# A two-layer decoder with eight experts on one core: expert columns loaded 2048 and 1536 wide, gate and up in the same four banks

## The chip, the cores and the metric

The kernel runs on one core of a Trainium2 chip. The metric is the device time of one execution in microseconds (us). TensorE (PE) multiplies, ScalarE (ACT) and VectorE (DVE) work elementwise, GpSimd (POOL) here mostly issues gathers and stores, and SyncE (SP) issues the weight loads. PSUM has eight banks of 128 x 512 float32, into which PE accumulates.

## The reference, cut to what matters

Layer 0 is attention and a dense SwiGLU, layer 1 a gated linear recurrence and then the part that the change touches, routed SwiGLU experts: 256 tokens, width 1024, hidden width 3584, 8 experts, 2 per token.

```python
def expert_block(args):
    xb, e = args
    return (jax.nn.silu(xb @ w_gate[e]) * (xb @ w_up[e])) @ w_down[e]
```

Everything is float32. An expert's three matrices are 14 MiB each, and all eight experts are read: 336 MiB of weights.

## The kernel before, in words

**Units.** All weights pass through the core in units of 1 MiB (128 partitions x 2048 float32). SP loads a unit into one of seven raw buffers (`RAW`, L408) once DVE has finished with the unit seven places earlier. A float32 product is made of products of rounded parts: ACT rounds the unit to `w_hi` in two halves (L802, L807), DVE subtracts to get `w_lo` in two halves (L1229, L1234), and PE multiplies. There are three split buffers (`SPL`), so ACT may begin unit u only when PE has finished unit u - 3. PE needs three matmuls for each 128 x 512 block (L1870 to L1872, `triple`), or two where an expert has at most 64 rows and both parts of its rows are packed into one operand (L1876, L1877, `pair`): 12 or 8 matmuls to a unit.

**Phases.** An expert needs 28 units of gate and up columns and 14 of down rows. A first stretch does gate and up of expert 0; then come seven phases of 42 units, each with the down units of one expert among the gate and up units of the next; last 14 down units alone. In a phase the 28 gate/up units are 14 pairs; behind each pair from the fourth on (`LAG` = 3) stands one down unit, and the last three down units stand at the end. Small (packed) and large experts alternate, so a phase is one of three kinds: large down with the next one's up packed (the first, fourth and sixth phase: "large-down"), packed down with large gate and up (second, fifth, seventh: "small-down"), and all large (third). Only the up half of a small expert is packed, its gate half is not.

**Banks before.** Gate columns go into banks 0 and 1 (`GATE`), up columns into banks 2 and 3 (`UP`), in stages of 1024 columns: two pairs of gate, two pairs of up, three times, and one narrow stage of 512 columns. ACT takes a finished gate bank through Silu into `H` (L1072), DVE multiplies the up bank into it (L1493); each frees its bank. Banks 4 and 5 (`TR`) take transposes of the previous expert's `H` blocks (L2083; ACT and DVE bring them to `h_hi` and `h_lo`, L1458, or in small phases L1466 and L1471), banks 6 and 7 the down product. In the seventh phase PE also transposes a one-hot matrix into bank 4, which ACT copies to `ST` (L1109). Near the end of the other phases PE transposes the rows gathered for the next expert into banks 1 and 3 (L2385), and DVE forms their low part (L1740).

**Order.** Every engine's order is written out by hand; engines meet at semaphores (`unit_done`, `lo_half`, `full`, `free` of a bank). ACT and DVE run a fixed number of units ahead: before a bank of a stage is taken, `split_to(units + SPL)` has them split the three units behind the stage's last one.

Of the kernel before, what the change touches and what calls it, by code (L numbers as in the profile page):

```python
# [18 lines left out]
TOK = P * TT  # L19
# [69 lines left out]
WIDE = 3  # L89
# [55 lines left out]
def build(nc, x, positions, g_mix, g_ffn, g_final, w_in_attn, w_out_attn, attn_sinks, w_in_rec,  # L145
# [3 lines left out]
    with ctx:  # L149
# [103 lines left out]
        ybuf = w_at(4608, D)  # L253
        y_hi = [t_lo[:, 4 * m:4 * m + 4, 0:CAP] for m in range(2)]
# [116 lines left out]
        FILLS = {GATE: 4, GATE + 1: 3 + 1, UP: 4, UP + 1: 3 + 1, TR: 4, TR + 1: 3, YB: 1, YB + 1: 1}  # L371
        FULLS = {GATE + 1: 1, UP + 1: 1, TR: 4, TR + 1: 3}
# [7 lines left out]
        Y_FREED, TR_FREED = (13, 14), 26  # L380
# [6 lines left out]
        def _(sp):  # L387
# [5 lines left out]
            def load(src, k):  # L393

                seen = n.step("unit")
                if k >= RAW:
                    sp.wait_ge(lo_done, n.at("unit", RAW))
                shape = src.shape
                dst = raw[:, k % RAW, :]
# [76 lines left out]
        def _(pool):  # L476
# [175 lines left out]
            pool.wait_ge(free[TR], TR_FREED)  # L652
# [96 lines left out]
        def _(act):  # L749
# [37 lines left out]
            def split_to(k):  # L787

                while n.count.get("half", 0) < 2 * k:
                    at = n.count["half"] = n.count.get("half", 0) + 1  # L790
                    u, r = (at + 1) // 2, ((at + 1) // 2 - 1) % RAW
                    if at % 2:
                        n.step("unit")
                        n.step(f"loaded{r}", 16)
# [253 lines left out]
            for m, b in enumerate((GATE + 1, UP + 1)):  # L1048
# [6 lines left out]
            def gather_hi(rows_t):  # L1055

                for m, b in enumerate((GATE + 1, UP + 1)):
# [4 lines left out]
            assert (n.count[f"fill{YB}"], n.count[f"fill{YB + 1}"]) == Y_FREED  # L1062
            start = U0 + GU

            def gate_rows(w, units):

                banks = 2 if w < WIDE else 1
                split_to(units + SPL)
                for m in range(banks):
                    b = 2 * w + m  # L1070
                    wait_units(units, GATE + m)
                    act.activation(H[:, 0, b * BLK:(b + 1) * BLK], bank[GATE + m][:],  # L1072
                                   ACT.Silu).then_inc(free[GATE + m], 1)
                    saw_product(UP + m)
# [21 lines left out]
            def phase(small, last=False):  # L1096

                for w in range(WIDE + 1):
                    if w == 0:
                        hidden(0, small)  # L1100
                        hidden(1, small)
                    elif w < WIDE:
                        hidden(2 * w, small)
                    gate_rows(w, start + behind_pair(4 * w + 1 if w < WIDE else 4 * w))
                    if w:
                        hidden(2 * w + 1 if w < WIDE else 2 * w, small)
                    if last and w == 1:
                        wait_full(TR)
                        act.activation(ST[:], bank[TR][:, 0:TOK], ACT.Copy).then_inc(free[TR], 1)  # L1109
# [4 lines left out]
                else:  # L1114
                    split_to(start + behind_pair(2 * FB - 1) + SPL)
                    act.wait_ge(unit_done, unit_at(start + behind_pair(2 * FB - 1)))
                    gather_hi(t_hi)
# [4 lines left out]
            for w in range(WIDE):  # L1122
                gate_rows(w, U0 + 8 * w + 4)
                if w == 1:
                    split_to(U0 + 16 + SPL)
                    wait_full(TR)
                    act.activation(token_f[:, 0:LAST_COL], bank[TR][:, 0:LAST_COL], ACT.Copy).then_inc(free[TR], 1)
                    assert n.count[f"fill{TR}"] == TR_FREED
            gate_rows(WIDE, U0 + 8 * WIDE + 2)
            gather_hi(t_lo)  # L1130
# [6 lines left out]
            with act.Fori(0, before) as i:  # L1137
                n.enter(i, dict(ROUND, **{f"loaded{r}": 16 * FFN_UNITS // RAW for r in range(RAW)}, stored=16))
# [43 lines left out]
        def _(dve):  # L1182
# [542 lines left out]
            for m, b in enumerate((GATE + 1, UP + 1)):  # L1725
# [9 lines left out]
            def gather_lo(rows_t):  # L1735

                for m, b in enumerate((GATE + 1, UP + 1)):
# [9 lines left out]
            def up_rows(w, units):  # L1747

                split_to(units + SPL)
                for m in range(2 if w < WIDE else 1):  # L1750
                    saw_product(GATE + m)
                    wait_units(units, UP + m)
                    h_block(2 * w + m, 0, UP + m, GATE + m)
# [12 lines left out]
            def phase(small, last=False):  # L1766

                for g in range(FB):
                    hidden(g, small)
                    if g % 2 or g == FB - 1:  # L1770
                        up_rows(g // 2, start + behind_pair(min(2 * g + 1, 2 * FB - 1)))
# [5 lines left out]
                else:  # L1777
                    gather_lo(t_hi)
# [4 lines left out]
            for w in range(WIDE):  # L1783
                up_rows(w, U0 + 8 * w + 8)
                if w == 1:
                    saw(TR)
            split_to(U0 + 8 * WIDE + 2 + SPL)
            gather_lo(t_lo)
            up_rows(WIDE, U0 + GU)
# [52 lines left out]
        def _(pe):  # L1842
# [233 lines left out]

            def expert_transposes(g, into=0):
# [6 lines left out]
                last.then_inc(full[b], 1)  # L2084

# [19 lines left out]
            def down_unit(j, small=False, into=0, to=(YB, YB + 1)):  # L2105
# [3 lines left out]
                if u == 0 and (into or g % 2 == 0 or g + 2 >= FB):  # L2109
                    drained(TR + hp)  # L2110
# [388 lines left out]
```

## Time and profile before

| | us |
|---|---|
| median of 3 runs (lowest, highest) | 1420.55 (1416.99, 1420.91) |
| span of the profiled execution, first to last instruction | 1416.6 |

The profiled execution is one of the same program; its span is 4.0 us under the median and 0.4 us under the lowest run, so little lies around a span. On a page, a busy share is an average over stages. PE's matmuls are pipelined: a listed duration (0.39 us) is longer than the step from one start to the next, and only the steps tell whether PE waited.

### The profile page before, as it was taken

The page shows a single profiled execution, that of the slowest core. Times are in us where ns is not written, and L with a number is a line of the kernel's source. Part 1 is how long each engine was busy: PE and PEld are TensorE (multiplying, and loading weights), DVE is VectorE, ACT ScalarE, POOL GpSimd, SP SyncE. Part 2 cuts the span into 40 slices and gives each one's busy share as a digit, 9 for nine tenths or more (in the row PEclk, how much of TensorE's full clock was granted, in tenths as well). Part 3 has the DMA queues.
Part 4 walks back from the last instruction along what each step waited for, and adds up shares of the span by engine and source line. Part 5 has one row for each costly group of instructions (what it writes and reads, how often), then busy time and mean ns, then how long its engine had stood idle before and what let it go on. Part 6 is the DMA issues. An engine that isn't in the chain of part 4 may idle for free.

```text
span 1416.6 us, 19280 instructions
## 1 busy us (share of the span) xinstructions
PE 1384.1 (98%) x6746; PEld 1146.6 (81%) x6746; DVE 1201.1 (85%) x1455; ACT 997.2 (70%) x1247; POOL 165.1 (12%) x206
## 2 busy tenths in 40 slices
PE   8989999999999999999999999999999999999997
PEld 6858888888988887888888788888888878887876
DVE  7876554544887679999999999999999999999898
ACT  7666444444632577788888877788888888888885
POOL 1000200000244048300010000010020010010002
PEclk9999999999999999999999999999999999999999
DMA  9526785554543459999999999999999999999994
GB/s 333 203 66 203 289 335 183 201 175 154 179 149 110 158 142 393 403 409 409 410 408 410 409 407 406 387 375 410 406 412 412 407 406 413 409 411 414 399 415 155
DMA packets 134174, 452.48 MB, mean 319 GB/s; under 512 B 9514, under 2 KB 18818, under 8 KB 119744
## 3 DMA queue, kind: packets, MB, share of 16 engines
q1 hardware_dynamic: 126752, 433.09, 79.6%
q0 software_dynamic: 5456, 17.06, 3.3%
q10 hardware_dynamic: 1872, 1.12, 0.3%
q8 instruction: 54, 0.88, 0.2%
q14 instruction: 40, 0.33, 0.1%
HBM read 438.90 MB, written 14.17 MB: 320 GB/s over the span
## 4 chain that ended last, share of the span: by engine, by line
PE 76%; DVE 10%; DMA 3%; issue 3%; ACT 2%; DVEq 0%; ACTq 0%; SPq 0%
PE bank L1870 22%; PE bank L1872 21%; PE bank L1871 21%; DVE w_lo L1234 4%; DVE w_lo L1229 4%; DMA raw<-in_w_gate_moe_dram 3%; PE bank L1876 3%; PE bank L1877 3%; PE bank L2083 2%; PE bank L2258 1%; ACT w_hi L802 1%; DVE work L1493 1%; ACT w_hi L807 1%; PE bank L1891 1%; PE bank L2073 0%
## 5 line engine op out<-in xcount | busy, mean ns | idle before, releaser
L802 ACT ACTIVATE w_hi<-raw 128x1024 fp32r<-128x1024 f32 x411 | 435.4, 1059 | 352.5 <-PE bank L1872 325.7
L1229 DVE TENSOR_TENSOR w_lo<-raw,w_hi 128x1024 fp32r<-128x1024 f32 x411 | 506.1, 1231 | 145.0 <-ACT w_hi L802 143.7
L1234 DVE TENSOR_TENSOR w_lo<-raw,w_hi 128x1024 fp32r<-128x1024 f32 x411 | 506.7, 1233 | 0.1
L1870 PE MATMUL bank<-w_hi,t_hi 128*128 128x512 f32 (+1 forms) x1088 | 430.8, 396 | 2.4 <-DVE w_lo L1234 1.6
L807 ACT ACTIVATE w_hi<-raw 128x1024 fp32r<-128x1024 f32 x411 | 429.8, 1046 | 0.2 <-DMA raw<-in_w_in_attn_dram 0.2
L1871 PE MATMUL bank<-w_lo,t_hi 128*128 128x512 f32 (+1 forms) x1088 | 421.9, 388 | 0.0
L1872 PE MATMUL bank<-w_hi,t_hi 128*128 128x512 f32 x672 | 262.5, 391 | 0.0
L1870 PEld LDWEIGHTS bank<-w_hi,t_hi 128*128 128x128 f32 x1088 | 205.2, 189 | 44.7 <-issue 2.8
L1871 PEld LDWEIGHTS bank<-w_lo,t_hi 128*128 128x128 f32 x1088 | 204.9, 188 | 40.8 <-issue 1.0
L1872 PE MATMUL bank<-w_hi,t_lo 128*128 128x512 f32 (+1 forms) x472 | 182.3, 386 | 0.0
L1870 PE MATMUL bank<-w_hi,h_hi 128*128 128x512 f32 x408 | 162.7, 399 | 2.0 <-DVE w_lo L1229 1.6
L1872 PE MATMUL bank<-w_hi,h_lo 128*128 128x512 f32 x408 | 159.5, 391 | 0.0
L1871 PE MATMUL bank<-w_lo,h_hi 128*128 128x512 f32 x408 | 158.9, 390 | 0.0
L1872 PEld LDWEIGHTS bank<-w_hi,t_hi 128*128 128x128 f32 x672 | 126.2, 188 | 27.3
L1872 PEld LDWEIGHTS bank<-w_hi,t_lo 128*128 128x128 f32 x472 | 88.7, 188 | 18.3
L1870 PEld LDWEIGHTS bank<-w_hi,h_hi 128*128 128x128 f32 x408 | 76.7, 188 | 20.4 <-DVE w_lo L1229 3.7
L1872 PEld LDWEIGHTS bank<-w_hi,h_lo 128*128 128x128 f32 x408 | 76.6, 188 | 16.4
L1871 PEld LDWEIGHTS bank<-w_lo,h_hi 128*128 128x128 f32 x408 | 76.7, 188 | 14.8
L1876 PE MATMUL bank<-w_hi,h_hi 128*128 128x512 f32 x168 | 66.8, 398 | 4.8 <-ACT ST L1109 2.8
L1877 PE MATMUL bank<-w_lo,h_hi 128*128 128x512 f32 x168 | 65.9, 392 | 0.0
L676 POOL TENSOR_TENSOR slot_now<-slot_at,unit_of 128x1 uint32<-128x1 uint32 x4 | 5.0, 1260 | 412.5 <-ACT work L1093 412.5
L1876 PE MATMUL bank<-w_hi,t_hi 128*128 128x512 f32 x112 | 43.7, 390 | 0.0
(368 smaller groups left out, 1373.1 us busy)
## 6 DMA issues: line engine op xcount, KB each, us to landing
raw<-in_w_gate_moe_dram SPq DMA_DIRECT2D x112, 1024.0 KB, 9.3
raw<-in_w_up_moe_dram SPq DMA_DIRECT2D x112, 1024.0 KB, 9.5
raw<-in_w_down_moe_dram SPq DMA_DIRECT2D x112, 1024.0 KB, 9.7
raw<-in_w_in_rec_dram SPq DMA_DIRECT2D x16, 1024.0 KB, 5.5
raw<-in_w_gate_dense_dram SPq DMA_DIRECT2D x14, 1024.0 KB, 5.2
raw<-in_w_up_dense_dram SPq DMA_DIRECT2D x14, 1024.0 KB, 5.1
raw<-in_w_down_dense_dram SPq DMA_DIRECT2D x14, 1024.0 KB, 4.9
raw<-in_w_in_attn_dram SPq DMA_DIRECT2D x8, 1024.0 KB, 14.9
```

The source lines that it names most:

```text
L802: act.activation(w_hi[:, (u - 1) % SPL, half], raw[:, r, half], ACT.Copy).then_inc(hi_half, 1)
L807: act.activation(w_hi[:, (u - 1) % SPL, half], raw[:, r, half], ACT.Copy).then_inc(hi_done, 1)
L1229: dve.tensor_tensor(w_lo[:, s, half], raw[:, r, half], w_hi[:, s, half].bitcast(F32), ALU.subtract).then_inc(lo_half, 1)
L1234: dve.tensor_tensor(w_lo[:, s, half], raw[:, r, half], w_hi[:, s, half].bitcast(F32), ALU.subtract).then_inc(lo_done, 1)
L1493: dve.tensor_tensor(hb, hb, bank[up_bank][:], ALU.mult).then_inc(free[up_bank], 1)
L1870: pe.matmul(o, lh, rh, start=start, stop=False)
L1871: pe.matmul(o, lh, rl, start=False, stop=False)
L1872: return pe.matmul(o, ll, rh, start=False, stop=stop)
L1876: pe.matmul(o, packed, rh, start=start, stop=False)
L1877: return pe.matmul(o, packed, rl, start=False, stop=stop)
L1891: last = pe.transpose(bank[TB[j]][:, c * TOK + t * P:c * TOK + (t + 1) * P], rows_of[:, t, k * P:(k + 1) * P], ident[:])
L2083: last = pe.transpose(bank[b][:, c * P:(c + 1) * P], rows_h[:, c // 2, c % 2, :], ident[:])
```

## The change

Gate and up columns now come in two stages of different width: stage 0 and 1 are 2048 columns of gate, then of up, eight units each, a unit being 128 rows (one `k`) by 2048 columns; stages 2 and 3 are the other 1536 columns, six units each, a unit being one `k` by 1536 columns and one block of 512 from the rows 6 or 7, in two DMAs. Runs in memory are thus 8192 bytes, or 6144 and 2048, where they were 4096 and, in the narrow stage, 2048. Gate uses banks 0 to 3 (0 to 2 in the later stage), and inside the phases up uses the same banks. Silu goes to a place of its own, `silu_at`, since `H` still holds the previous expert. The gathered rows of the next expert are transposed into banks 4 and 3. In the first stretch up uses banks 4 to 7.

```diff
+STAGES = ((0, 8, 4), (0, 8, 4), (4, 6, 3), (4, 6, 3))
+STAGE_PAIR = (0, 4, 8, 11, 14)
+ROW_BANKS = (TR, 3)
...
             def expert_unit(u, e):
                 if u >= GU:
                     return dv[:, bass.ds(e, 1), u - GU]
-                if u >= 8 * WIDE:
-                    h = u % 2
-                    return (gv, uv)[u % 4 // 2][:, bass.ds(e, 1), 4 * h:4 * h + 4, WIDE * 2 * BLK:]
-                w, h = u // 8, u % 4
-                return (gv, uv)[u % 8 // 4][:, bass.ds(e, 1), 2 * h:2 * h + 2, w * 2 * BLK:(w + 1) * 2 * BLK]
+                if u < 16:
+                    return (gv, uv)[u // 8][:, bass.ds(e, 1), u % 8:u % 8 + 1, 0:UNIT]
+                w, j = (gv, uv)[(u - 16) // 6], (u - 16) % 6
+                k, c = 6 + j // 3, UNIT + j % 3 * BLK
+                return w[:, bass.ds(e, 1), j:j + 1, UNIT:], w[:, bass.ds(e, 1), k:k + 1, c:c + BLK]
...
+                hidden(0, small)
+                hidden(1, small)
+                gate_rows(0, start + behind_pair(STAGE_PAIR[1] - 1))
+                hidden(2, small)
+                hidden(3, small)
+                if last:
+                    wait_full(TR)
+                    act.activation(ST[:], bank[TR][:, 0:TOK], ACT.Copy).then_inc(free[TR], 1)
+                hidden(4, small)
+                gate_rows(2, start + behind_pair(STAGE_PAIR[3] - 1))
...
                 for g in range(FB):
                     hidden(g, small)
-                    if g % 2 or g == FB - 1:
-                        up_rows(g // 2, start + behind_pair(min(2 * g + 1, 2 * FB - 1)))
+                    if g == 3:
+                        up_rows(1, start + behind_pair(STAGE_PAIR[2] - 1))
+                    if g == FB - 1:
+                        up_rows(3, start + behind_pair(STAGE_PAIR[4] - 1))
...
                 if u == 0 and (into or g % 2 == 0 or g + 2 >= FB):
-                    drained(TR + hp)
+                    pe.wait_ge(free[TR + hp], rows_in[hp])
...
+                    if u == 0 and m == at:
+                        open_bank(to + m)
...
                     if last and j == DOWN - 2:
-                        drained(UP)
                         expert_transposes(0, into=1)
```

The matmuls, splits and elementwise instructions of a phase are the same in number. Three places in the order matter below. PE in the first phase, behind eight pairs and five down units, before the change: an `H` block is transposed into bank 4, then gate begins a stage.

```order
L2083 MATMUL bank4<-ident,work 128x128 [waits free4]
L2083 MATMUL bank4<-ident,work 128x128 x3
L1870 MATMUL bank0<-w_hi,t_lo 128x512 [waits lo_half,free1,free0]
L1871 MATMUL bank0<-w_lo,t_lo 128x512
L1872 MATMUL bank0<-w_hi,t_lo 128x512
```

and now:

```order
L2130 MATMUL bank4<-ident,work 128x128 [waits free4]
L2130 MATMUL bank4<-ident,work 128x128 x3
L1915 MATMUL bank0<-w_hi,t_lo 128x512 [waits free0,lo_half]
L1916 MATMUL bank0<-w_lo,t_lo 128x512
L1917 MATMUL bank0<-w_hi,t_lo 128x512
L1915 MATMUL bank1<-w_hi,t_lo 128x512 [waits free1]
```

The wait on bank 0 stands at the same row, but bank 0 was last filled by gate two stages earlier before, and by up in the stage just ended now. DVE at the same place, now (L1498 is the old L1458, L1269 and L1274 the old L1229 and L1234, L1797 the old L1493):

```order
L1498 TENSOR_TENSOR h_lo<-bank5,h_hi 128x512 [waits hh_done,full5]
L1269 TENSOR_TENSOR w_lo<-raw,w_hi 128x1024 [waits hi_half]
L1274 TENSOR_TENSOR w_lo<-raw,w_hi 128x1024 [waits hi_done]
L1797 TENSOR_TENSOR work<-work,bank0 128x512 [waits unit_done,free0]
L1797 TENSOR_TENSOR work<-work,bank1 128x512 [waits unit_done,free1]
L1797 TENSOR_TENSOR work<-work,bank2 128x512 [waits unit_done,free2]
L1797 TENSOR_TENSOR work<-work,bank3 128x512 [waits unit_done,free3]
```

Before, two products stood there, from banks 2 and 3. Now there are four in a row, and PE's next stage fills three of the four banks that they free. PE at the end of the pairs of a phase, where the next expert's rows are transposed, before and now:

```order
L2385 MATMUL bank1<-ident,work 128x128 [waits free1,row_block]
L2385 MATMUL bank1<-ident,work 128x128 x3
L2385 MATMUL bank3<-ident,work 128x128 [waits free3]
```

```order
L2436 MATMUL bank4<-ident,work 128x128 [waits free4,row_block]
L2436 MATMUL bank4<-ident,work 128x128 x3
L2436 MATMUL bank3<-ident,work 128x128 [waits free3]
```

The first transposes moved from bank 1 to bank 4, which the last `H` block's transposes have filled shortly before and DVE's `h_lo` frees.

## Rows read from the trace of the kernel before

**Rows 1.** The page's head: span.

```profile
span 1416.6 us, 19280 instructions
```

**Rows 2.** Busy time by window (PE, PEld, DVE, ACT, POOL; clock, DMA share, GB/s).

```profile
1164.00:1303.00 139.00, 138.81 (x630) 114.33 (x629) 135.31 (x131) 117.67 (x134) 4.15 (x3) 1.00 1.02 412
```

**Rows 3.** The chain that ended last, at 702: start, us, what.

```profile
702.07 0.23 PE bank L1871
```

**Rows 4.** Waits, 1164 to 1303: total us, times, longest.

```profile
ACT w_hi L802 <- DMA raw<-in_w_gate_moe_dram: 6.7, 12, 1.7
...
PEld bank L1870 <- DVE w_lo L1229: 1.2, 3, 0.6
```

**Rows 5.** Windows with loads of 4096-byte runs, then of 8192-byte runs.

```profile
1024.10:1044.60 20.50, 20.50 (x95) 16.80 (x94) 20.50 (x22) 16.53 (x21) 5.35 (x3) 1.00 1.02 410
...
1123.00:1133.00 10.00, 10.00 (x46) 8.27 (x45) 10.00 (x11) 8.56 (x10) 0.00 (x0) 1.00 1.01 417
```

**Rows 6.** Timeline, first phase: PE, then DVE (start, us, engine, line).

```profile
647.03 0.47 PE L1870 MATMUL bank<-w_hi,t_lo 128*128 128x512 f32 x1
...
649.67 1.28 DVE L1493 TENSOR_TENSOR work<-work,bank 128x512 f32<-128x512 f32 x2
```

**Rows 7.** Costliest groups, 690 to 800: busy us, mean ns of one.

```profile
L1493 DVE TENSOR_TENSOR work<-work,bank 128x512 f32<-128x512 f32 x7 | 4.5, 679 | 0.0
...
L1072 ACT ACTIVATE work<-bank 128x512 f32<-128x512 f32 x7 | 3.8, 581 | 0.0
```

**Rows 8.** Timeline, end of the first phase: PE, then DVE.

```profile
689.05 1.04 PE L2385 MATMUL bank<-ident,work 128*128 128x128 f32 x8
...
690.14 0.68 DVE L1458 TENSOR_TENSOR h_lo<-bank,h_hi 128x512 fp32r<-128x512 f32 x1
```

**Rows 9.** Timeline, second phase: PE, then DVE.

```profile
756.29 0.47 PE L1870 MATMUL bank<-w_hi,t_hi 128*128 128x512 f32 x1
...
758.40 1.28 DVE L1493 TENSOR_TENSOR work<-work,bank 128x512 f32<-128x512 f32 x2
```

**Rows 10.** Timeline, second phase, behind the eighth down unit: PE, then ACT.

```profile
778.71 0.39 PE L1870 MATMUL bank<-w_hi,t_hi 128*128 128x512 f32 x1
...
778.12 1.05 ACT L807 ACTIVATE w_hi<-raw 128x1024 fp32r<-128x1024 f32 x1
```

**Rows 11.** Timeline, end of the second phase: PE, then DVE.

```profile
799.19 1.03 PE L2385 MATMUL bank<-ident,work 128*128 128x128 f32 x8
...
804.09 0.50 PE L1876 MATMUL bank<-w_hi,h_hi 128*128 128x512 f32 x1 [0.23 <-DVE h_hi L1471]
...
807.02 0.50 PE L1876 MATMUL bank<-w_hi,h_hi 128*128 128x512 f32 x1 [0.82 <-DVE w_lo L1229]
...
803.62 0.42 DVE L1471 TENSOR_TENSOR h_hi<-work,h_hi 128x256 fp32r<-128x256 f32 x1
```

**Rows 12.** Timeline, start of the first phase: PE, then DVE.

```profile
593.86 0.63 PE L2083 MATMUL bank<-ident,work 128*128 128x128 f32 x4
...
597.49 0.68 DVE L1493 TENSOR_TENSOR work<-work,bank 128x512 f32<-128x512 f32 x1
```

**Rows 13.** Timeline, third phase: PE, then DVE.

```profile
868.98 0.47 PE L1870 MATMUL bank<-w_hi,t_hi 128*128 128x512 f32 x1
...
869.43 1.27 DVE L1493 TENSOR_TENSOR work<-work,bank 128x512 f32<-128x512 f32 x2
```

**Rows 14.** Timeline, seventh phase: PE alone.

```profile
1307.16 0.49 PE L1876 MATMUL bank<-w_hi,h_hi 128*128 128x512 f32 x1 [2.81 <-ACT ST L1109]
...
1308.65 0.63 PE L1876 MATMUL bank<-w_hi,h_hi 128*128 128x512 f32 x1
...
1312.06 0.39 PE L1871 MATMUL bank<-w_lo,t_hi 128*128 128x512 f32 x1
...
1359.37 0.75 PE L2083 MATMUL bank<-ident,work 128*128 128x128 f32 x4 [1.66 <-DVE work L1493]
```

**Rows 15.** Busy time by window, 1308 to 1313 (columns as Rows 2).

```profile
1308.00:1313.00 5.00, 5.00 (x19) 4.01 (x18) 3.64 (x5) 2.00 (x2) 0.00 (x0) 0.66 1.01 411
```

More of the change, by code:

```diff
@@ L87, with stage_of, phase_unit @@
 LAG = 3
-WIDE = 3
+STAGES = ((0, 8, 4), (0, 8, 4), (4, 6, 3), (4, 6, 3))
+STAGE_PAIR = (0, 4, 8, 11, 14)
+ROW_BANKS = (TR, 3)
+FIRST_ROW_BANKS = (3, YB + 1)
+GATHER_BANKS = (1, YB + 1)
+def stage_of(pair):
+    return sum(pair >= p for p in STAGE_PAIR[1:])
+def phase_unit(at):
+    order = []
+    for pair in range(2 * FB):
+        order += [2 * pair, 2 * pair + 1] + ([GU + pair - LAG] if pair >= LAG else [])
+    return (order + list(range(GU + 2 * FB - LAG, FFN_UNITS)))[at % FFN_UNITS]
 def behind_pair(pair):
@@ L253, in build @@
         ybuf = w_at(4608, D)
+        silu_at = [w_at(10240 + b * BLK if b < 4 else 5632 + (b - 4) * BLK, BLK) for b in range(FB)]
         y_hi = [t_lo[:, 4 * m:4 * m + 4, 0:CAP] for m in range(2)]
@@ L1060, in gather_hi, with gate_rows @@
                                    ACT.Copy).then_inc(th_done, 1)
-            assert (n.count[f"fill{YB}"], n.count[f"fill{YB + 1}"]) == Y_FREED
             start = U0 + GU
-            def gate_rows(w, units):
-                banks = 2 if w < WIDE else 1
+            def gate_rows(stage, units, up_at=0):
+                first, _, banks = STAGES[stage]
                 split_to(units + SPL)
                 for m in range(banks):
[L1070 to L1074, printed above, removed]
+                    b = first + m
+                    wait_units(units, m)
+                    to = H[:, 0, b * BLK:(b + 1) * BLK] if up_at else silu_at[b]
+                    act.activation(to, bank[m][:], ACT.Silu).then_inc(free[m], 1)
+                for m in range(banks):
+                    saw_product(up_at + m)
             def hidden(g, small):
@@ L1096, in phase @@
             def phase(small, last=False):
[L1098 to L1109, printed above, removed]
+                hidden(0, small)
[8 more added lines that the diff above has]
+                gate_rows(2, start + behind_pair(STAGE_PAIR[3] - 1))
+                hidden(5, small)
+                hidden(6, small)
                 if last:
@@ L1745, in _, with up_rows @@
             start = U0 + GU
-            def up_rows(w, units):
+            def up_rows(stage, units, up_at=0):
+                first, _, banks = STAGES[stage]
                 split_to(units + SPL)
[L1750 to L1753, printed above, removed]
+                for m in range(banks):
+                    saw_product(m)
+                    drained(m)
+                    wait_units(units, up_at + m)
+                    b = first + m
+                    hb = H[:, 0, b * BLK:(b + 1) * BLK]
+                    dve.tensor_tensor(hb, hb if up_at else silu_at[b], bank[up_at + m][:],
+                                      ALU.mult).then_inc(free[up_at + m], 1)
             def hidden(g, small):
@@ L2388, in _, with block_pair, phase @@
             gather()
[L2390 to L2406 removed]
+            def block_pair(at, rows_t, small, rows_at, up_at=0):
+                stage = stage_of(at)
+                to = up_at if stage % 2 else 0
+                for h in range(2):
+                    u = 2 * (at - STAGE_PAIR[stage]) + h
+                    if stage == 0 and u in (0, KC // 2):
+                        b, count = rows_at[u // (KC // 2)]
+                        pe.wait_ge(free[b], count)
+                    expert_unit(stage, u, unit(), rows_t, small and stage % 2 == 1, to)
+            def phase(small_down, small_next, rows_t, row_banks=ROW_BANKS, last=False):
                 before = n.count["u"]
+                rows_at = [(b, n.at(f"fill{b}")) for b in row_banks]
                 for at in range(2 * FB):
```

145 lines of the change are left out of this document (74 added, 71 removed).

## The prediction

> **What bounds the kernel now.** I read the page first, then busy time by window, the chain of work that ended last, the waits, and at last the timelines of PE, ACT and DVE around the places that the change moves. All of it is measured against the profiled span [rows 1], 4.0 us under the median of the runs; what I add to one I add to the other.
>
> The window of 139 us in [rows 2] shows three resources at their limit at once: PE listed busy all through, DVE for 135 us, the DMA share at 1.02. That tells no bound yet, since a listed matmul outlasts its step. The chain does: a matmul advances it by 0.23 us [rows 3] (0.227 unrounded), so a unit of 12 takes 2.73 us, one of 8 takes 1.82, and in this stretch PE leaves only 1.2 us of listed waits, all short and for DVE's `w_lo` [rows 4]. ACT does wait for loads (6.7 us for gate units, [rows 4]), but what it loses is covered by the three split buffers, and PE hardly sees it. **PE is the bound**, with DVE, ACT and DMA each only a few per cent behind. So a shorter load is worth nearly nothing, and any new wait of PE goes into the time in full.
>
> **What the longer runs give.** In windows where the loads in flight have 4096-byte runs the core moves 410 GB/s, where they have 8192 it moves 417 [rows 5]. A 1 MiB unit is then 2.56 or 2.51 us. Per phase 16 of 42 units gain 0.05 us, and the four units of 2048-byte runs gain too: some 1 to 2 us of DMA time in a phase of 107 (42 x 1.049 MB at 410 GB/s). Its worth is bounded from both sides: PE's own waits in the stretch where loads are last, 1.2 us, above, and nothing below. I take 0. The second DMA of a unit adds 12 issues to a phase on SP, which I take as hidden by the units already in flight; without that cover they would cost DMA time that PE again does not wait for while it is slower than now.
>
> The Trainium skill, DMA: Bandwidth & Descriptors, section "Why small descriptors are slow (HBM only)", gives each packet a fixed overhead of about 3 cycles on top of one per 32 bytes; by it 8192-byte runs would be an estimated 1.1% faster than 4096-byte ones, and the two windows show 1.7%. By the page or by the windows, the sum gets nothing as long as PE is the bound.
>
> **What the bank order costs.** Before, a gate bank had a stage of up to be drained in, and the reverse. Now four banks serve both, so PE's first matmul of a stage waits for the engine that drains the stage just ended, and that engine splits three more units first. The only cover is one down unit (2.73 or 1.82 us) and sometimes a set of `H` transposes (0.5 us; 0.63 with its tail in [rows 12]). The trace of before has the draining instructions at the very same places, so the stops can be read as differences.
>
> *Up to gate, behind pair 8.* DVE's product now must free bank 0 before gate can begin. In the first phase PE would begin at 647.03, while DVE comes to the product at 649.67 [rows 6] and one product takes 0.68 [rows 7]: 650.35, a stop of 3.3 us. Later banks come at 0.6 us a product against 0.68 for three matmuls, so no more is added. In the second phase it is 756.29 against 758.40 + 0.68 = 759.08 [rows 9], 2.8 us; with DVE less behind because of the stops ahead of it, 2.5. In the all-large phase 868.98 against 869.43 + 0.68 [rows 13]: 1.1.
>
> *Gate to up.* ACT takes the four Silus right after a split. In the small-down phases up begins at 778.71, ACT's split ends at 778.12 + 1.05 and a Silu takes 0.58 [rows 7, 10]: 1.0 us, in the narrow stage; elsewhere transposes or a large down unit cover it.
>
> *Gathered rows.* They now go first into bank 4, which the last `H` block has just taken. In a large-down phase PE wants it at 689.05, DVE's `h_lo` frees it at 690.14 + 0.68 [rows 8]: 1.8 us. In a small-down phase PE wants it at 799.19 and DVE frees it at 803.62 + 0.42 [rows 11]: 4.85, but the splits ahead of it take at least 3.9 from the end of the last pair, and I take 4.4. In a small-down phase this stop swallows two of today behind it, listed at 0.23 and 0.82 [rows 11]; a listed matmul of 0.39 us outlasts its step by 0.16, so the steps are longer by 0.4 and 1.0.
>
> *Start of the first phase.* The first `H` transposes go to bank 4, which now holds up columns of the first stretch. PE wants it at 593.86, DVE frees it at 597.49 + 0.68 [rows 12]: 4.3 us.
>
> *Seventh phase.* Two stops of today go. The one of 2.81 us for `ST` [rows 14] came because a down unit waited for any use of bank 4; the wait now stands for the right use, and the next wait for `ST` is one down unit later, inside the up-to-gate stop. The wait of 1.66 us for `UP` [rows 14] is deleted. With the same 0.16 they are 3.0 and 1.8. In their place stand 2.5 and 1.0.
>
> **The clock.** After the stop of 2.81 us the clock granted to PE fell to the lower of its two levels: from 1308.65 to 1312.06 PE does six matmuls and a set of transposes, 6 x 0.227 + 0.51 = 1.87 us of work, in 3.41 [rows 14], and the window's mean clock is 0.66 [rows 15]. That cost 1.5 us. A stop at least as long as this one I price with the same 1.5: the start, three up-to-gate stops of 3.3, two row stops of 4.4. Below, it is nothing.
> The Trainium skill, TensorE: Matmul & The Clock Gate, in "Why this matters for your kernels", says that idle gaps between bursts of matmuls bring the array back to half rate; [rows 14, 15] agree, and it speaks against this change, which makes such gaps. Without the rule's effect the sum would be 9 us less.
>
> **The sum.**
> - start: 4.3
> - three large-down phases: 3 x (3.3 + 1.8) = 15.3
> - two small-down phases: 2 x (2.5 + 1.0 + 4.4 - 1.4) = 13.0
> - the all-large phase: 1.1
> - seventh phase: 2.5 + 1.0 - 3.0 - 1.5 (its drop of the clock) - 1.8 = -2.8
> - clock: 6 x 1.5 = 9.0
> - loads: 0
>
> Together 39.9. Up units of a small expert now stand eight together instead of four, and there DVE is slower than PE: in [rows 2] it is busy 135 us while 412 GB/s bring 54.6 units, 2.5 us a unit with all else that it does, against PE's 1.82. This can make DVE later at its products; PE's waits ahead of a stop can make the stop shorter. I leave the two against each other and take **40**: a span of 1457 and a time of 1420.55 + 40, 1460.
>
> **The rivals.**
> 1. *The stops come, but shorter, and the clock holds.* For it: the clock fell once only, after the longest stop, and the small-down stops were read at places where DVE was late. With 3.0 and 1.6 in the large-down phases and 2.2, 0.8 and 3.9 less 1.4 in the small-down ones it is 4.2 + 13.8 + 11.0 + 0.8 - 3.3 = 26.5, so 1447; with a few more of them covered, 1435. Against it: the order of DVE at these places does not change.
> 2. *DMA is the bound, and longer runs pay: faster.* The place is the stretch from 1164 on, where loads come last. If its 139 us, and the phases before it, went at the rate of the loads, 2 us for each of seven phases would come off: 1420.55 - 14 = 1407. It decides once the stops of a phase stay under 2 us. Against it: [rows 4], and that every stop of PE gives the loads time.
> 3. *The stops hit slack and nothing moves:* the engines behind PE catch up and the later waits of today vanish, 1420. But PE itself has almost no wait to give up [rows 2, 4].
> 4. *Worse:* the clock also falls after the stops of 2.5 us (3 x 1.5), and DVE's lateness in the packed up stage adds 1 to 2 us in three phases: 1460 + 4.5 + 5 = 1470, up to 1480.
>
> **Chances.** My forecast (1448 to 1466) 0.55; rival 1 (1428 to 1448) 0.20; rival 4 (1466 to 1480) 0.14; rival 2 0.06; rival 3 0.03; 0.02 for the rest, slower. Two measurements of this kernel under 0.3% apart can't be told from no change; so faster 0.06, same 0.04, slower 0.90. The range leaves out rivals 2 and 3, the lower half of rival 1 and the top of rival 4: 1438 to 1474.
>
> **What would show it.** Right: PE idle before the first gate matmul of the third stage in each phase, released by DVE's product, 3 us in the first, fourth and sixth phase; PE idle before the row transposes, released by `h_lo`; a stop of 4 us at the first phase's first `H` transposes; several short drops of the granted clock; DMA share below 1 behind the stops, and no wait of ACT for loads late in the kernel. Wrong: PE's steps of 0.23 us running on through these places, a row stop released by something other than DVE, or a load at the end of ACT's waits in most phases.

## The result and the profile after

The changed kernel takes 1469.17 us (median of 4 runs, 1468.64 to 1471.39) against 1420.73 for the one before on the same chip: 48 us more, a ratio of 1.035 (95% interval 1.0336 to 1.0364). The forecast of 1460 was right in its sign and its main mechanism and 9 us short; the stated range, 1438 to 1474, holds the time.

The head of the page of the changed kernel, for [rows 1]:

```profile
span 1467.0 us, 19577 instructions
...
PE 1401.8 (96%) x6746; PEld 1154.2 (79%) x6746; DVE 1207.2 (82%) x1455; ACT 997.6 (68%) x1247; POOL 159.4 (11%) x206
```

The work is the same, the span is 50.4 us longer. PE is listed 17.7 us busier than the 1384.1 us of before with the same number of matmuls, so some of them must have run slower. The view of waits, from 590 us to the end of the expert part: what PE waited for, on which engine, total us, times, longest.

```profile
PE bank L1915 <- DVE work L1797: 16.9, 7, 3.5
PE bank L2436 <- DVE h_hi L1511: 7.9, 2, 4.0
PE bank L2436 <- DVE h_lo L1498: 5.1, 3, 1.8
PE bank L2130 <- DVE work L1797: 4.2, 1, 4.2
PE bank L1915 <- ACT work L1112: 3.7, 6, 0.9
PE bank L1915 <- DVE h_lo L1498: 1.3, 1, 1.3
PE bank L2130 <- ACT ST L1145: 0.9, 1, 0.9
PE bank L1921 <- DVE w_lo L1269: 0.8, 1, 0.8
```

The predicted stops can be read off line by line: up to gate (L1915, DVE's product L1797), gathered rows in the two small-down phases (L2436, `h_hi`) and in the three large-down ones (`h_lo`), the start (L2130, a product), gate to up (L1915, ACT's Silu L1112). The last three lines, 3.0 us, stand in the seventh phase and just behind it. Together 40.8 us in 22 waits; the same view of the kernel before gives 8.5 in 11. A listed wait is 0.16 us short, as the prediction said, so the stops added 32.3 + 11 x 0.16 = 34.1 us. Eleven of the waits stand behind a set of transposes, which is listed at 0.63 us and takes 0.38 to the next matmul's start where nothing waits; they are 0.25 short, so 34.1 is about 1 us low.

The up-to-gate stop of the first phase, for [rows 6], on PE's timeline (start, us, instruction, idle before it and releaser):

```profile
653.68 0.63 PE L2130 MATMUL bank<-ident,work 128*128 128x128 f32 x4
657.71 0.54 PE L1915 MATMUL bank<-w_hi,t_lo 128*128 128x512 f32 x1 [3.41 <-DVE work L1797]
658.05 0.63 PE L1916 MATMUL bank<-w_lo,t_lo 128*128 128x512 f32 x1
658.48 0.63 PE L1917 MATMUL bank<-w_hi,t_lo 128*128 128x512 f32 x1
...
661.43 0.40 PE L1915 MATMUL bank<-w_hi,t_lo 128*128 128x512 f32 x1
661.67 0.40 PE L1916 MATMUL bank<-w_lo,t_lo 128*128 128x512 f32 x1
```

and DVE at that time:

```profile
654.62 1.22 DVE L1269 TENSOR_TENSOR w_lo<-raw,w_hi 128x1024 fp32r<-128x1024 f32 x1
655.75 1.22 DVE L1274 TENSOR_TENSOR w_lo<-raw,w_hi 128x1024 fp32r<-128x1024 f32 x1
656.89 2.47 DVE L1797 TENSOR_TENSOR work<-work,bank 128x512 f32<-128x512 f32 x4
```

Two things are to be seen. The product that PE waits for stands behind the last of the splits ahead of it and begins the moment it ends; PE's matmul follows 0.8 us after. And behind the stop PE's step is 0.43 us (658.05 to 658.48) until 661.43, then 0.24: the clock fell to the lower of its two levels, 1.2 of 2.4 GHz. The clock by window (columns as [rows 2]), around the start, behind the up-to-gate stop above, behind the first such stop of a small-down phase (listed at 2.34 us), and behind the second (2.2 us):

```profile
597.00:604.00 7.00, 6.17 (x18) 5.05 (x19) 2.66 (x5) 0.70 (x2) 0.00 (x0) 0.55 0.96 395
657.00:662.00 5.00, 4.29 (x12) 3.41 (x13) 4.63 (x6) 0.00 (x0) 0.00 (x0) 0.66 1.03 410
...
773.00:778.00 5.00, 4.09 (x11) 3.25 (x12) 4.83 (x7) 0.58 (x1) 0.00 (x0) 0.66 1.03 413
...
1126.00:1131.00 5.00, 3.62 (x16) 2.97 (x17) 5.00 (x8) 1.67 (x3) 0.00 (x0) 1.00 1.03 409
```

In the phases the trace has seven stretches at the lower level, three of 6.8 us and four of 3.4, 34 us in all. Before there was one of 3.4 [rows 15].

### The profile page after: what moved, and what is told of

Read it like the earlier page. It is cut to its first block, busy times and chain, and to the rows that moved or that the text cites. A ratio compares the mean times of both kernels' runs of the same rounds, so it can differ in the third digit from the quotient of the medians.

```text
span 1467.0 us, 19577 instructions
## 1 busy us (share of the span) xinstructions
PE 1401.8 (96%) x6746; PEld 1154.2 (79%) x6746; DVE 1207.2 (82%) x1455; ACT 997.6 (68%) x1247; POOL 159.4 (11%) x206
## 4 chain that ended last, share of the span: by engine, by line
PE 73%; DVE 13%; issue 5%; ACT 4%; DVEq 0%; ACTq 0%
PE bank L1915 22%; PE bank L1917 21%; PE bank L1916 21%; DVE w_lo L1269 5%; DVE w_lo L1274 5%; PE bank L1921 2%; PE bank L1922 2%; ACT w_hi L842 1%; ACT w_hi L847 1%; PE bank L2130 1%; PE bank L2309 1%; ACT work L1112 1%; PE bank L2436 1%; PE bank L1936 0%; DVE h_lo L1498 0%
## 5 line engine op out<-in xcount | busy, mean ns | idle before, releaser
L1269 DVE TENSOR_TENSOR w_lo<-raw,w_hi 128x1024 fp32r<-128x1024 f32 x411 | 506.9, 1233 | 187.8 <-ACT w_hi L842 185.9
L1274 DVE TENSOR_TENSOR w_lo<-raw,w_hi 128x1024 fp32r<-128x1024 f32 x411 | 507.1, 1234 | 0.4 <-ACT w_hi L847 0.4
L1915 PE MATMUL bank<-w_hi,t_hi 128*128 128x512 f32 (+1 forms) x1088 | 432.7, 398 | 19.8 <-DVE work L1797 13.5
L1917 PE MATMUL bank<-w_hi,t_hi 128*128 128x512 f32 x672 | 264.2, 393 | 0.0
L1915 PEld LDWEIGHTS bank<-w_hi,t_hi 128*128 128x128 f32 x1088 | 206.0, 189 | 66.3 <-issue 9.0
L1915 PE MATMUL bank<-w_hi,h_hi 128*128 128x512 f32 x408 | 162.5, 398 | 1.3 <-DVE h_lo L1498 1.3
L1915 PEld LDWEIGHTS bank<-w_hi,h_hi 128*128 128x128 f32 x408 | 76.7, 188 | 19.3 <-issue 2.4
L1921 PE MATMUL bank<-w_hi,t_hi 128*128 128x512 f32 x112 | 45.4, 406 | 0.0
```

What stands on the lines that cost most here:

```text
L1269: dve.tensor_tensor(w_lo[:, s, half], raw[:, r, half], w_hi[:, s, half].bitcast(F32), ALU.subtract).then_inc(lo_half, 1)
L1274: dve.tensor_tensor(w_lo[:, s, half], raw[:, r, half], w_hi[:, s, half].bitcast(F32), ALU.subtract).then_inc(lo_done, 1)
L1915: pe.matmul(o, lh, rh, start=start, stop=False)
L1917: return pe.matmul(o, ll, rh, start=False, stop=stop)
L1921: pe.matmul(o, packed, rh, start=start, stop=False)
```

## The experiments

| kernel | median us | ratio to before, 95% interval | listed PE waits, us |
|---|---|---|---|
| changed | 1469.17 | 1.0336 to 1.0364 | 40.8 |
| e1: rows into bank 5 | 1463.27 | 1.0288 to 1.0331 | 35.6 |
| e2: products one split earlier | 1456.19 | 1.0241 to 1.0285 | 28.5 |
| e3: both | 1445.51 | 1.0163 to 1.0204 | 23.8 |
| e4: loads in short runs | 1469.31 | 1.0327 to 1.0371 | 40.7 |
| e5: three stops filled | 1468.66 | 1.0327 to 1.0355 | 31.6 |
| e14: long stops filled | 1457.15 | 1.0245 to 1.0273 | 11.6 |
| e8: e3 and early product | 1436.19 | 1.0097 to 1.0128 | 17.8 |
| e9: e3, DVE splits narrowed | 1422.48 | 1.0003 to 1.0022 | 11.8 |
| e12: e8, DVE splits narrowed | 1414.49 | 0.9944 to 0.9974 | 6.5 |
| e13: e12, short runs | 1417.36 | 0.9962 to 0.9983 | 8.5 |
| e11: before, DVE splits narrowed | 1417.24 | 0.9966 to 0.9985 | 5.7 |
| e10: before, two waits mended | 1418.01 | 0.9973 to 0.9991 | 6.3 |

The kernel before had 1420.07, 1420.20 and 1420.53 us in the three sets of runs. Waits are those of the profiled execution from 590 us to the end of the expert part; idle matmuls that fill a stop (e5, e14) are not in them.

The theory at this point was the prediction's: the bank turn costs, through stops and through the clock behind them. Its rivals were the loads, and DVE's whole work.

**e1_rows: another bank for the gathered rows.**

```diff
-ROW_BANKS = (TR, 3)
+ROW_BANKS = (TR + 1, 3)
```

> One part of the change moved on: the gathered rows go into banks 5 and 3 in place of 4 and 3, so PE's row transposes no longer wait for the last H block's low part. My theory (PE stops where a bank has just been filled, and each stop is lost in full): the row stops of the changed kernel, 1.8 to 1.9 us in three phases and 4.2 and 4.0 in two, go, with three clock windows of 3.4 us behind them (1.5 each); the stops that they swallowed, PE waiting for the split of the phase's last unit, come back at about 1.5 to 2 us a phase. Net 8 to 11 us less: 1458 to 1461. Rival (DVE is late anyway, and the stop only moves to the next wait): within 3 us of 1469.

1463.27 us, 6 us less: under the 8 to 11 of the theory, over the 3 of its rival. The 13.0 us of waits at L2436 are gone; in their place stand 8.1 us for DVE's `w_lo` two or three units later, where the changed kernel lists 0.8. So more than half of this stop was DVE being late, which PE meets wherever it next needs DVE.

**e2_split and e3_both: the products one split earlier, alone and with e1.** The line is the same in ACT's and DVE's order.

```diff
-                split_to(units + SPL)
+                split_to(units + SPL - 1)
```

> ACT and DVE split two units, not three, behind a stage before they drain its banks; nothing else differs from the changed kernel. My theory: the stops before a stage (3.5 us in three phases, 2.4 in two, 1.1 in one, 0.5 and 1.0 for Silu in three) and the 4.4 at the first phase's start fall below 1 us each, some 26 us, and 7 clock windows of 1.5 go with them; the row stops stay. 1430 to 1440. Rival (the wider units or their two DMAs make loads late, the stops are where that shows): within 5 us of 1469, with PE waiting for w_lo instead.

> Both edits: two units split ahead, rows into banks 5 and 3. My theory: hardly a stop longer than 2 us is left, the clock stays up, and what remains of the change is its gain in the seventh phase (some 5 us) against 1 to 2 us a phase at its end: 1412 to 1425, level with the kernel before or a little under it. Rival (something else of the change costs time: its loads, or the longer packed stages): above 1430.

e2 1456.19, e3 1445.51: both moved the right way, and both missed the theory by 15 us and more; e3 came out where its rival had it, above 1430. The view of waits of e3, from 590 us on:

```profile
PE bank L1915 <- DVE work L1797: 9.5, 6, 2.4
PE bank L1915 <- DVE w_lo L1269: 5.3, 3, 1.8
PE bank L1921 <- DVE w_lo L1269: 4.7, 3, 2.0
```

Two remainders show. Some 10 us of waits for `w_lo` stand at the last units of the phases. And the waits for the product, 16.9 before, are still 9.5: the up-to-gate stop of the small-down phases did not move (2.4 us). What I had overlooked there: the small `H` block just ahead of the product (`hidden(3)`) itself asks DVE for two splits more before its `h_hi`, so the splits ahead of the product stayed as they were.

**e4_short: the 8192-byte runs alone undone.** The units of the later stages keep their 6144 and 2048 bytes.

```diff
+                    w = (gv, uv)[u // 8]
+                    return tuple(w[:, bass.ds(e, 1), u % 8:u % 8 + 1, c:c + 2 * BLK] for c in (0, 2 * BLK))
```

> The changed kernel with its 8192-byte runs cut to 4096 (each of the sixteen wide units loaded by two DMAs of 1024 columns); banks and order as in the changed kernel. My theory (PE is the bound, loads have slack): 1469 within 3. Rival (longer runs give time that the stops hide): 5 to 14 us more, 1474 to 1483, and ACT waiting for loads.

1469.31, no difference. In the changed kernel the 8192-byte runs are worth nothing that shows, and its loss belongs to the new order of stages and banks.

**e5_fill and e14_fill_all: the clock without the stops.** Idle matmuls into a bank that nobody reads keep PE from standing still. e5 has them in the up-to-gate stops of the three large-down phases:

```diff
+                    if stage == 2 and u == 0 and small:
+                        drained(TR + 1)
+                        for _ in range(FILLERS):
+                            pe.matmul(bank[TR + 1][:], rows_t[:, 0, 0:CAP], w_hi[:, s, 0:BLK], start=True, stop=True)
```

> The changed kernel, with 13 idle matmuls (2.95 us, into a bank that nobody reads) put in the up-to-gate stop of the three large-down phases, so that PE doesn't stand still there. They leave the stop as long as it is (3.5 to 3.6 us) and take only what the clock lost behind it: in the changed kernel four windows of 3.41 us at the lower clock stand behind these three stops. Theory (each such window costs PE about 1.5 us, in full): the windows go, and 4 x 1.5 = 6 us with them, 1463 (1461 to 1465). Rival (while PE is slow, DVE catches up, and what PE gets back it then waits for DVE): the windows go and the time stays at 1467 to 1470.

e5 took 1468.66: no gain, as its rival said, but not for the rival's reason. Inside the three phases PE did get back 1.7, 1.6 and 2.9 us, 6.2 for four stretches of 3.4. It lost most of them again to the clock at other places, at stops of unchanged length: 2.6 us in the fifth phase, 1.6 in the seventh and 1.5 ahead of the experts, each with a stretch at the lower level that the changed kernel does not have there. The one in the seventh phase, on PE's timeline of e5:

```profile
1355.59 0.74 PE L2131 MATMUL bank<-ident,work 128*128 128x128 f32 x4 [0.86 <-ACT ST L1146]
1357.49 0.47 PE L1916 MATMUL bank<-w_hi,t_hi 128*128 128x512 f32 x1 [1.16 <-DVE work L1798]
1357.80 0.56 PE L1917 MATMUL bank<-w_lo,t_hi 128*128 128x512 f32 x1
1358.15 0.63 PE L1918 MATMUL bank<-w_hi,t_hi 128*128 128x512 f32 x1
```

Two stops of 0.86 and 1.16 us with four transposes between them were enough here; in the changed kernel the same pair of stops left the clock at its higher level.

The filling need not be what moved the drops. In e4 nothing is filled, and every stop of PE in the phases is within 0.05 us of the changed kernel's; it too has ten times 3.4 us at the lower level, but partly elsewhere. Behind the fourth phase's up-to-gate stop the clock held in e4 and fell in the changed kernel; behind the fifth phase's stop of 2.19 us it was the other way round. e4's stop in the fourth phase, then the clock behind both:

```profile
1009.98 0.50 PE L1920 MATMUL bank<-w_hi,t_hi 128*128 128x512 f32 x1 [3.36 <-DVE work L1802]
```

```profile
1010.00:1015.00 5.00, 5.00 (x22) 4.11 (x23) 4.82 (x6) 1.93 (x2) 0.00 (x0) 1.00 1.03 413
1124.00:1129.00 5.00, 4.78 (x14) 3.80 (x15) 4.24 (x6) 0.14 (x1) 0.00 (x0) 0.66 1.04 417
```

So which stop costs a stretch differs between two kernels with the same stops, and e5's result is not a price of the clock; e14's is.

e14 has them at all the long stops, `idle(b, count)` being so many matmuls into bank b:

```diff
+                    if at == 0 and row_banks == FIRST_ROW_BANKS:
+                        idle(0, 17)
+                    if at == 8 and not last and (small_next or small_down):
+                        idle(TR, 13 if small_next else 9)
...
+                        if small_next or small_down:
+                            idle(3, 16 if small_down else 7)
```

> The changed kernel with idle matmuls into a free bank at each of its long stops and not only at three: 17 at the start of the first phase, 13 and 9 behind pair 8 in the large-down and small-down phases, 7 and 16 ahead of the gathered rows, each somewhat shorter than its stop, so that no stop gets longer. With three stops filled, the four windows of the lower clock behind them went and gave 6.1 us inside their phases, but new windows stood behind stops of 2.4 and of 0.9 with 1.2 us that had none in the changed kernel. Theory (the clock is worth 1.5 us a window wherever it falls): with every long stop filled nearly all ten windows go, 1454 (1452 to 1457). Rival (what PE gets back is lost to DVE, or windows come behind the stops of about 1 us that are left): 1462 to 1468.

e14 took 1457.15, 12.0 us less, just past the upper edge of the theory's range. By window, at the start and at the first up-to-gate stop:

```profile
597.00:604.00 7.00, 6.64 (x32) 5.24 (x30) 4.13 (x6) 2.61 (x3) 0.00 (x0) 1.00 0.93 379
653.00:660.00 7.00, 6.55 (x32) 5.35 (x31) 6.74 (x9) 2.15 (x4) 0.00 (x0) 1.00 1.02 410
```

The clock stays at its higher level where it was at 0.55 and 0.66. Over the first six phases, none of which keeps a stretch at the lower level, e14 is 14.0 us shorter (694.0 against 708.0, from the last matmul of one phase to that of the next). It gives 1.6 back in the seventh, where the pair of stops above dropped the clock again. So the clock cost 14 us for ten times 3.4 us at the lower level, 1.4 us each, and no later wait for DVE took them back.

**e8_early_product: DVE's order in the small-down phases, on top of e3.**

```diff
                     hidden_sum(g)
+                    if g == 3:
+                        up_rows(1, start + behind_pair(STAGE_PAIR[2] - 1))
                     split_to(to + 2)
...
-                    if g == 3:
+                    if g == 3 and not small:
                         up_rows(1, start + behind_pair(STAGE_PAIR[2] - 1))
```

> The kernel with both edits (rows into bank 5, one split less ahead of the products) and one more: in the small-down phases DVE takes the four products of the first up stage before the two splits of the third small H block instead of behind them. There the up-to-gate stop of 2.57 us had not moved by the earlier edit. Theory (the product is late only because of its place in DVE's queue, behind a split whose buffer PE frees with the last up unit): the stop shrinks below 1 us in both phases, and one window of the lower clock goes: 2 x 1.8 + 1.5 = 5 us less than the kernel with both edits, 1440 (1438 to 1442). Rival (DVE is late by its whole work, and a product taken earlier only makes the next split late): the stop comes back at a later unit, 1444 to 1446.

1436.19 us, 9.3 less than e3, more than either expected. DVE in the second phase, first e3, then e8:

```profile
762.51 1.21 DVE L1269 TENSOR_TENSOR w_lo<-raw,w_hi 128x1024 fp32r<-128x1024 f32 x1
763.64 1.21 DVE L1274 TENSOR_TENSOR w_lo<-raw,w_hi 128x1024 fp32r<-128x1024 f32 x1
764.78 0.41 DVE L1511 TENSOR_TENSOR h_hi<-work,h_hi 128x256 fp32r<-128x256 f32 x1
765.12 2.47 DVE L1797 TENSOR_TENSOR work<-work,bank 128x512 f32<-128x512 f32 x4
```

```profile
762.38 2.48 DVE L1797 TENSOR_TENSOR work<-work,bank 128x512 f32<-128x512 f32 x4
764.77 1.22 DVE L1269 TENSOR_TENSOR w_lo<-raw,w_hi 128x1024 fp32r<-128x1024 f32 x1
```

The product is 2.7 us earlier, and the waits for it fall from 9.5 to 3.5 us: the stop is gone in full in the second and fifth phase, where I had left it 0.8 us, and in the seventh, which I had not counted. e3 has three stretches at the lower level, e8 one. No later wait grew, so in the small-down phases the stop was the order alone.

**e9_narrow_lo, e11_before_narrow, e12_early_narrow: DVE's time.** In all three an eighth of the columns of each `w_lo` of the expert units behind the first stretch is not formed; the first of two halves:

```diff
-                        half = slice(0, UNIT // 2)
+                        half = slice(0, UNIT // 2 - CUT * (u > U0 + GU))
```

> The kernel with both edits, with each DVE split of an expert unit narrowed from 1024 to 896 columns (an eighth of w_lo stays as an earlier unit left it, so the result is off), to give DVE back about 0.25 us of 2.27 in each unit; nothing else moves. Theory (what is left over the kernel before is DVE, whose splits stand back to back through the packed up units and which is late at the last units of a phase): the 1.4 us of short waits in the packed stages and the last-unit stops of 1.9 to 2.2 us go, and the stops at the bank turns shrink: 15 to 20 us less, 1425 to 1432. Rival (the loads, or the order alone, hold it): 1440 to 1446.

> The kernel before with the same narrowing of the DVE splits of the expert units from 1024 to 896 columns (an eighth of w_lo stays as an earlier unit left it). It is the control of the narrowed run: that one gave 23 us to the kernel with both edits. Theory (DVE is what the turn of four banks made late, and in the kernel before PE waits for it for 5 us in all): 1415 to 1418. Rival (less work for DVE makes any version faster, and nothing of it belongs to the bank turn): 1408 or less.

> Both edits, the early product of the small-down phases and the narrowed DVE splits (896 of 1024 columns, an eighth of w_lo stays as an earlier unit left it) in one kernel. Theory (two separate causes are left: the product's place in DVE's queue, worth 9 us alone, and DVE's time in a unit, worth 23 alone; the first shows in the up-to-gate stops of 2.2 us that the narrowed run still had in its small-down phases, the second elsewhere): 1413 to 1417. Rival (both give back the same waits): 1419 to 1422.

e9 1422.48, 23.0 us less than e3 and more than the 15 to 20 of its theory; the control e11 1417.24, only 3.3 less than before. So it is not that any version gains as much from less DVE work: DVE had hardly been on the path before, and with four banks in turn it was. Where, the windows show (columns as [rows 2]), over the same six units of the packed up stage in the fourth phase (four packed up units, two down units), first the changed kernel, then e12:

```profile
990.78:1004.36 13.58, 13.58 (x57) 10.12 (x56) 13.58 (x13) 11.88 (x14) 0.00 (x0) 1.00 1.00 398
```

```profile
965.66:978.35 12.69, 12.69 (x57) 10.52 (x56) 12.54 (x14) 11.57 (x13) 0.00 (x0) 1.00 1.02 420
```

56 steps of 0.227 are 12.7 us. e12 takes just that; the changed kernel takes 0.9 more, with DVE busy for all of 13.58 us and no wait long enough for the view of waits. Such short steps, neither behind a listed stop nor at the lower level, make the changed kernel slower than e12 by 1.4, 1.4 and 1.3 us in the three large-down phases, and by at most 0.3 in any other. e9 still waits 5.0 us for products, in the up-to-gate stops of its small-down phases; e12, where those go too, took 1414.49, as the theory of two separate causes said.

**e13_early_narrow_short: the loads again, where PE no longer stops.** e12 with the edit of e4.

> The kernel with both edits, the early product and the narrowed DVE splits (an eighth of w_lo stays as an earlier unit left it), with the 2048-column units loaded by two DMAs of 1024 columns, so in runs of 4096 bytes again. Theory (PE is the bound, the long runs are worth nothing even where the stops are gone): within 2 us of the same kernel with long runs. Rival (loads decide once PE stops little): 4 to 10 us slower than that.

1417.36, between the two expectations: 2.9 us more than e12, with ranges that just don't meet (1413.3 to 1415.9, 1416.5 to 1418.0). ACT's waits for loads in the sixth phase, first e13, then e12:

```profile
ACT w_hi L846 <- DMA raw<-in_w_down_moe_dram: 3.3, 7, 0.5
ACT w_hi L846 <- DMA raw<-in_w_up_moe_dram: 1.7, 3, 0.6
ACT w_hi L846 <- DMA raw<-in_w_gate_moe_dram: 1.6, 3, 0.5
```

```profile
ACT w_hi L843 <- DMA raw<-in_w_down_moe_dram: 1.5, 3, 0.5
...
ACT w_hi L843 <- DMA raw<-in_w_up_moe_dram: 0.2, 1, 0.2
ACT w_hi L843 <- DMA raw<-in_w_gate_moe_dram: 0.2, 1, 0.2
```

and the windows of that phase (columns as [rows 2]), in the same order:

```profile
1147.00:1255.00 108.00, 106.05 (x478) 86.64 (x477) 95.52 (x101) 90.75 (x101) 4.52 (x5) 1.00 1.02 411
```

```profile
1145.00:1250.00 105.00, 104.88 (x477) 86.83 (x476) 94.91 (x101) 90.19 (x101) 4.10 (x5) 1.00 1.02 415
```

With short runs ACT waits 6.6 us for loads there, with long ones 1.9, and PE, which has no listed wait with long runs, has 2.0 us of them. The phase is 109.4 us against 106.6, the other six are equal. That is all that the 8192-byte runs are worth, and only once neither the bank turn nor DVE covers it. e11, which has the short runs of the kernel before and the same narrowed splits, shows the same: 109.4 us in its sixth phase, 106.7 in its fourth.

**e10_before_waits: the kernel before with its two waits mended.**

```diff
-                    drained(TR + hp)
+                    pe.wait_ge(free[TR + hp], rows_in[hp])
...
+                    if one_hot:
+                        wait_full(TR)
+                        act.activation(ST[:], bank[TR][:, 0:TOK], ACT.Copy).then_inc(free[TR], 1)
...
-                        drained(UP)
```

> The kernel before, with the two waits of its seventh phase mended and nothing of the long loads: a down unit waits for the use of bank 4 that it needs and not for the newest, ACT copies ST out one split earlier, and the wait for UP near the end is left out, as in the changed kernel. Theory (these two stops and the clock drop behind the first were paid in full): 3.0 + 1.5 + 1.8 = 6.3 us less, 1414.3 (1412.5 to 1416.5). Rival (DVE or the loads are late there anyway and take the place of these waits): 1419 to 1421.

1418.01, 2.2 us less than before, between theory and rival. Its waits of PE from 590 us on:

```profile
PE bank L1876 <- DVE h_hi L1471: 1.9, 3, 1.4
PE bank L1870 <- DVE w_lo L1229: 1.6, 4, 0.6
PE bank L1876 <- DVE w_lo L1229: 1.5, 2, 0.8
PE bank L1870 <- DVE h_lo L1458: 1.3, 1, 1.3
```

The stop for `ST` [rows 14] is gone and the clock holds: PE gains 4.65 us on the kernel before at that place, the 3.0 + 1.5 of the prediction. The wait for `UP` gave nothing: DVE is late there anyway, so 1.4 us for `h_hi` and 1.3 at the first unit of the last expert take its place and 1.2 of the gain with them; 1.1 had been lost ahead of it, most of that in the sixth phase. That leaves 2.4. Of all versions that do the whole work this is the fastest and the only one ahead of both kernels, of the one before by 0.1 to 0.3%.

## Why the prediction was right, and where it was off

*What bounds the kernel, and loads worth 0.* Right. e4 moved nothing, and e13 puts what the 8192-byte runs give at 2.9 us, in one phase, where nothing covers it. The Trainium skill, DMA: Bandwidth & Descriptors, "Why small descriptors are slow (HBM only)", was used for an estimated 1.1%; the windows of e12 and e13 have 415 against 411 GB/s, 1.0%.

*The stops.* Right, nearly one by one, each with its 0.16 us: start 4.3 predicted, 4.4 measured; up to gate in the large-down phases 3.3, measured 3.5 to 3.6; gathered rows there 1.8, measured 1.8 to 1.9; in the small-down phases up to gate 2.5, measured 2.5 and 2.4; gate to up 1.0, measured 1.1 and 0.9; rows 4.4, measured 4.2 and 4.0; all-large 1.1, measured 1.1. Without the clock the sum was 39.9 - 9.0 + 1.5 = 32.4; the listed waits give 34.1. One sentence on gate to up was wrong: in the first up stage of the small-down phases, said to be covered by the transposes, 0.6 and 0.5 us were left.

*The clock.* The price was right, the count was not. I took 1.5 us for each stop as long as the one of [rows 14] and "below, it is nothing", six in all, 9.0. Ten times 3.4 us at the lower level cost 14.0, by e14. In the profiled execution the six did drop it, but three of them (the start, one for the rows, one up to gate) cost two such stretches each, and a seventh stop of 2.34 us cost one, while the next of 2.2 us cost none. This is the term that was mis-sized, by 5.0 of the 10.5 us that the span is above the sum. The Trainium skill, TensorE: Matmul & The Clock Gate, "Why this matters for your kernels", says that idle gaps between bursts bring the array back to half rate; [rows 14] and these seven stops agree, the stop of 2.2 us here and that of 3.36 in e4, behind which the clock held, do not.

*The seventh phase.* -2.8 was predicted; the phase is 1.0 us shorter and the last down units 1.0 longer, so nothing. The step that failed is the gain of 1.8 from the deleted wait for `UP`: DVE's lateness replaces it, with waits of 0.8 us for `w_lo` and 1.3 for `h_lo` here, and e10 shows the like without the rest of the change. That is another 2.8 us, of which the two waits, less 0.3 that stood before, are 1.8.

*DVE in the packed up stages.* I set its lateness against shorter stops and took nothing for both. The stops did not get shorter, and DVE paces PE there: 0.9 us in the six units shown. The remaining 2.7 us of the 10.5 are of the size of what is left: such short steps cost 4.1 in the three phases against e12, the two small gate-to-up stops 1.1, and four short waits of the kernel before for `w_lo`, 2.2 with their 0.16, no longer stand. They were not separated further.

*The rivals.* The time, 1469, lies above the forecast's own 1448 to 1466, in the bracket of rival 4, and that rival described the excess best: the clock fell after a stop of 2.5 us too, and DVE came late in the packed stage. The stated range holds the time because it takes in the lower half of that rival. Rival 4 had its own amounts wrong as well: of its three stops of 2.5 us one dropped the clock, and the stretches that came double were in nobody's sum. Rival 1 fell with the ten stretches. Rivals 2 and 3 fell with e4 and with the waits.

*What lies beneath the stops.* Two causes, each removed on its own: the product's place in DVE's order behind splits that wait for PE itself (e2, e8), and DVE's time in a unit, once four products stand in a row and eight packed units together (e9, with e11 as control; the runs don't tell these two apart). With both taken out, and the rows in another bank, e12 stands 2.8 us under e11, ranges 1413.3 to 1415.9 and 1414.6 to 1419.0. That does not mean that nothing of the bank turn's cost is left, since two gains of the change stand against it. What PE still waits for in e12:

```profile
PE bank L1924 <- DVE w_lo L1270: 3.1, 3, 1.3
PE bank L2133 <- DVE work L1798: 1.2, 1, 1.2
PE bank L1918 <- DVE h_lo L1499: 1.1, 1, 1.1
```

By phases, on PE's timeline, e12 loses to e11 1.3 us in the first phase, 1.2 each in the second and fifth and 1.3 in the last down units, 5.0 together; it gains 2.9 in the sixth, where e11 waits for loads, and 3.8 in the seventh, where e11 still has the wait for `ST` that e10 mends. Narrowing the splits is no remedy, since it leaves work out; the best whole version with four banks in turn, e8, is still 1.1% slower than before. Whether part of DVE's splits could go to another engine was not tried.

## What to carry to other kernels

Where accumulator banks change hands between two producers, the first matmul of a stage waits for whoever drains the stage just ended: look where that drain stands in its engine's queue, and whether a piece of work ahead of it waits for the very matmuls that end the stage. An engine that is busy a few per cent less than the bound has its slack in the gaps between its bursts; lining up its work in longer bursts puts it on the path, and moving one stop (as in e1) then only moves the wait. Price a stop of PE with the clock behind it, and count several places that may drop it, not only those as long as the one that did.

## What the runs showed of the hardware

- The clock behind a stop isn't settled by the stop's length. 2.34 us cost 3.4 us at the lower level and 2.2 us none in the changed kernel; in e5 stops of 0.86 and 1.16 us with transposes between them cost 3.4, and in the changed kernel the same pair cost none. Stops of 3.4 to 4.2 us cost 3.4 us in some places and 6.8 in others, and one of 3.36 in e4 cost none.
- Such a drop can move, also where PE's stops stay as they are (e4). e5 took away four and the time stayed within 0.5 us; only filling nearly all the long stops (e14) brought 12.0. Executions of one kernel differ by it too: one of e2 took 1451.9 us at a mean clock of 0.992, another 1458.3 at 0.988.
- Idle matmuls of 2.95 us in a stop of 3.5 cost nothing and kept the clock at its higher level.
